# Stick-breaking attention by head pairs over two PSUM banks, with a reordered front and eight banks outside attention

### What does this kernel compute?

```python
def stick_breaking_attention(q, k, v):          # 8 heads of 64; blocks of 128 queries
    z = jnp.einsum('bqhd,bkhd->bhqk', qb, kb) * scale
    log_beta = jax.nn.log_sigmoid(z)
    log_keep = jnp.where(visible, jax.nn.log_sigmoid(-z), 0.0)
    tail = lax.cumsum(log_keep, axis=3, reverse=True) - log_keep
    a = jnp.where(visible, jnp.exp(log_beta + tail), 0.0)
    outs.append(jnp.einsum('bhqk,bkhd->bqhd', a, vb))

def reference(x, positions, ...):               # x (16, 2048, 1024)
    p = rmsnorm(x, g_mix) @ w_in
    q_sb, k_sb, v_sb, c_q, c_kv, k_rope = jnp.split(p, split_at, axis=-1)
    o_sb = stick_breaking_attention(q_sb, k_sb, v_sb)
    q = rmsnorm(c_q, g_cq) @ w_uq               # 8 latent heads, 64 + 32 rotary
    kv = rmsnorm(c_kv, g_ckv) @ w_ukv
    o_mla = mla_attention(q_nope, apply_rope(q_rope), k_nope, apply_rope(k_rope), v_mla)
    x = x + concat(rmsnorm(o_sb), rmsnorm(o_mla)) @ w_out
    u = causal_depthwise_conv(rmsnorm(x, g_ffn) @ w_up, conv_w, conv_b)   # width 3
    x = x + (silu(gate) * val) @ w_down         # 2816 wide
    return rmsnorm(x, g_final)
```

### Which lines change?

Both heads of a pair form one piece: two products into two adjacent banks, and one ScalarE instruction over both. Two bank pairs rotate. The carry is written to alternate buffers (a copy for newly visible columns in place of a cleared LKS). Steps run up to two pieces apart, and the weaving gets a slot "rest". Unit 0 has its own list, y_first, with both halves of its latent projections (y_mp) ahead of attention; the second sequence's tables move into unit 0's latent stage. Dense work ahead of BEFORE and after AFTER rotates over all eight banks. Removed lines are partly left out below.

```diff
-        return [(pair, hh, kb, max(0, (kb - 4 * T) * 128))
-                for pair in range(4) for kb in range(4 * T + 3, -1, -1) for hh in range(2)]
+        return [(pair, kb, max(0, (kb - 4 * T) * 128)) for pair in range(4) for kb in range(4 * T + 3, -1, -1)]
 
...
         n, p, d = u + 1, u - 1, u - 2
-        mp = y_mp(u)
+        mp = y_mp(u if u else -1)
...
...
                ("qh", p, 0), ("qk", n, 3), ("op", p, 6), ("hn", p, 0), ("qh", p, 1), ("op", p, 7), ("htr", p, 0),
                ("hn", p, 1), ("qh", p, 2), ("v", n, 0), ("htr", p, 1), ("hn", p, 2), ("qh", p, 3), ("v", n, 1),
                ("htr", p, 2), ("hn", p, 3), ("v", n, 2), ("htr", p, 3), ("v", n, 3), ("vstore", n, 0)]
-        return [it for it in st if 0 <= it[1] < NU and (it[0] != "tab" or it[1] == 0)]
+        return [it for it in st if 0 <= it[1] < NU]
+
+    def y_first():
+
+        mp = y_mp(0)
+        st = [("tab", 0, 0)] + [("xload", 0, i) for i in range(4)]
+        st += [("qn", 0, 0), ("qn", 0, 1), ("norm", 0, 0), ("tr", 0, 0), ("norm", 0, 1), ("qn", 0, 2), ("tr", 0, 1),
+               ("norm", 0, 2), ("qn", 0, 3), ("tr", 0, 2), ("norm", 0, 3), ("c", 0, 0), ("tr", 0, 3), ("c", 0, 1),
+               ("ctr", 0, 0), ("c", 0, 2), ("ctr", 0, 1), ("c", 0, 3), ("ctr", 0, 2), ("qk", 0, 4), ("ctr", 0, 3),
+               ("qk", 0, 5), ("krope", 0, 0), ("qk", 0, 6), ("qk", 0, 7), ("kstore", 0, 0)]
+        st += [("v", 0, i) for i in range(4)] + [("vstore", 0, 0)] + mp[:3]
+        for oc in range(4):
+            st += [("qk", 0, oc)] + mp[3 + 5 * oc:8 + 5 * oc]
+        return st + mp[23:]
 
     def woven(xs, ys):
...
         out = []
-        for t in range(len(p) + 4):
-            f = 512 - p[min(t, len(p) - 1)][3]
-            out += [("sa", u, t, f), ("sb", u, t, 3 * f)]
+        for t in range(len(p) + 2):
+            f = 512 - p[min(t, len(p) - 1)][2]
+            out += [("sa", u, t, f), ("sb", u, t, f), ("rest", u, t, 6 * f)]
         return out
...
 
-    ORDER = y_dense(-1)
+    ORDER = y_first()
+    BEFORE = len(ORDER)
     for u in range(NU):
         ORDER += woven(x_sb(u), y_dense(u))
-        ORDER += woven(x_ml(u), y_up(u - 1) if u >= 1 else [])
+        ORDER += woven(x_ml(u), y_up(u - 1) if u >= 1 else [("tab", 0, 1)])
+    AFTER = len(ORDER)
     ORDER += y_dense(NU) + y_up(NU - 1) + y_dense(NU + 1)
 
...
+    early = {}
 
     def ybank(key, takers=1):
+
         nonlocal ny
-        bk.use(key, 5 + ny % 3, takers)
+        bank = 5 + ny % 3 if BEFORE <= place < AFTER else ny % 8
+        if place < BEFORE:
+            early[bank] = key
+        bk.use(key, bank, takers)
         ny += 1
 
...
         o_ml = arena.take([128, 4, 512], BF16)
-        e_sb = [arena.take([128, 512], F32) for _ in range(2)]
-        sp_sb = [arena.take([128, 512], BF16) for _ in range(3)]
-        a_sb = [arena.take([128, 512], BF16) for _ in range(4)]
-        LKS = [arena.take([128, 512], BF16) for _ in range(4)]
+        e_sb = arena.take([128, 2, 512], F32)
+        sp_sb = [arena.take([128, 2, 512], BF16) for _ in range(2)]
+        a2_sb = [arena.take([128, 2, 512], BF16) for _ in range(2)]
+        a_sb = [a2_sb[i // 2][:, i % 2, :] for i in range(4)]
...
+        banks = [quad[:, i * 512:(i + 1) * 512] for i in range(4)]
+        banks += [es.enter_context(nc.psum_tensor("pb%d" % i, [128, 512], F32)) for i in range(4, 8)]
+        twin = {i: quad[:, i * 512:(i + 2) * 512].rearrange("p (a b) -> p a b", a=2) for i in (0, 2)}
         full = [sem("full%d" % i) for i in range(8)]
         free = [sem("free%d" % i) for i in range(8)]
...
                 if kind == "sa":
                     ps = SBP[T]
...
+                    s0, s1, s2 = lags(i, len(ps), 3)
                     if s0 is not None:
...
+                        pair, kb, ql = ps[s0]
                         kn = kv_no[(u, "s", pair)]
...
+                        fill((u, "z", s0))
+                        if u == 0 and s0 == 0:
+                            for bank in range(5):
+                                is_taken(pe, early[bank])
+                        if u and s0 == 0:
+                            last = len(MLP[(u - 1) % NT]) - 1
+                            for k in range(3):
+                                is_taken(pe, (u - 1, "mz", last - k))
+                            for h in (6, 7):
+                                is_taken(pe, (u - 1, "mo", h))
+                        p = twin[s0 % 2 * 2]
+                        if kb == 4 * T + 3:
                             pe.wait_ge(l_k[kn % 2], 16 * (kn // 2 + 1))
                             if pair == 0:
                                 for oc in range(4):
                                     is_taken(pe, (u, "qk", oc))
...
+                        for hh in range(2):
+                            ins = pe.matmul(p[:, hh, 0:512 - ql], lhsT=kslot[kn % 2][:, kb * 128:(kb + 1) * 128], rhs=Qz[u % 2][:, 2 * pair + hh, ql:512],
+                                            start=True, stop=kb < 4 * T, skip_group_check=True)
+                            if kb >= 4 * T:
+                                ins = pe.matmul(p[:, hh, 0:128], lhsT=ident, rhs=nstrict, start=False, stop=True, skip_group_check=True)
                         ins.then_inc(full[at[(u, "z", s0)][0]])
...
+                    if s1 is not None and ps[s1][1] < 4 * T + 3:
+                        pair, kb, ql = ps[s1]
+                        first_col = 128 if kb >= 4 * T else 0
+                        fill((u, "c", s1))
+                        p = twin[s1 % 2 * 2]
+                        pe.wait_ge(d_lks, lks_c.at[(u, s1 - 1)])
+                        for hh in range(2):
+                            pe.matmul(p[:, hh, first_col:512 - ql], lhsT=nones, rhs=carry[(sb_no[(u, s1)] - 1) % 2][:, hh, ql + first_col:512],
+                                      start=False, stop=False, skip_group_check=True)
                     if s2 is not None:
...
+                        pair, kb, ql = ps[s2]
+                        k = a_no[(u, "s", s2)]
                         kn = kv_no[(u, "s", pair)]
...
+                        opens = kb == 4 * T + 3
                         if opens:
                             fill((u, "o", pair))
                             pe.wait_ge(l_v[kn % 2], 16 * (kn // 2 + 1))
...
+                        wait_a(pe, u, "s", s2)
+                        for hh in range(2):
+                            for q in range(ql // 128, 4):
+                                last = kb == 0 and hh == 1 and q == 3
+                                ins = pe.matmul(banks[4][:, q * 128 + hh * 64:q * 128 + hh * 64 + 64], lhsT=a2_sb[k % 4 // 2][:, hh, q * 128 - ql:q * 128 - ql + 128],
+                                                rhs=vslot[kn % 2][:, kb * 128 + hh * 64:kb * 128 + hh * 64 + 64],
+                                                start=opens and hh == 0 and q == ql // 128, stop=last, skip_group_check=True)
+                        ins.then_inc(full[4] if kb == 0 else d_av)
+                elif kind == "sb":
+                    ps = SBP[T]
+                    s1 = lags(i, len(ps), 2)[1]
+                    if s1 is not None:
+                        pair, kb, ql = ps[s1]
+                        fill((u, "c", s1))
+                        p = twin[s1 % 2 * 2]
+                        wait_sp(pe, u, s1)
...
                 if kind == "sa":
                     ps = SBP[T]
...
+                    s0 = lags(i, len(ps), 1)[0]
+                    if s0 is not None:
+                        n = 512 - ps[s0][2]
+                        g = sb_no[(u, s0)]
+                        is_full(act, (u, "z", s0))
+                        if g >= 1:
+                            act.wait_ge(d_sp, g)
+                        act.activation(out=e_sb[:, :, 0:n], in_=twin[s0 % 2 * 2][:, :, 0:n], func=AF.Exp).then_inc(freed((u, "z", s0)))
                 elif kind == "sb":
                     ps = SBP[T]
...
+                    s0, s1 = lags(i, len(ps), 2)
+                    if s1 is not None:
+                        n = 512 - ps[s1][2]
+                        k = a_no[(u, "s", s1)]
+                        is_full(act, (u, "c", s1))
                         wait_av(act, k - 4)
...
+                        wait_av(act, k - 3)
+                        act.activation(out=a2_sb[k % 4 // 2][:, :, 0:n], in_=twin[s1 % 2 * 2][:, :, 0:n], func=AF.Exp).then_inc(freed((u, "c", s1)))
+                    if s0 is not None:
+                        n = 512 - ps[s0][2]
+                        g = sb_no[(u, s0)]
+                        is_taken(act, (u, "z", s0))
+                        if g >= 2:
+                            before = sb_list[g - 2]
+                            is_full(act, (before[0], "c", before[1]))
+                            if before in lks_c.at:
+                                act.wait_ge(d_lks, lks_c.at[before])
```

(119 more changed lines are left out.)

159 lines of the change are left out of this document (48 added, 111 removed).

### What did one profiled run look like?

One profiled execution on the slowest core, in us unless ns is written; L12 is line 12 of the kernel. 1 busy time (PEld: TensorE's weight loads), 2 busy tenths in 40 slices (PEclk: granted clock), 3 DMA queues, 4 the chain that ended last, 5 costly groups with the idle time before them and its releaser, 6 DMA issues.

```text
span 2839.1 us, 64388 instructions; the slowest of 8 cores (2808.2 to 2839.1 us)
## 1 busy us (share of the span) xinstructions
PE 2285.4 (80%) x17568; PEld 1397.2 (49%) x17568; DVE 1509.9 (53%) x3230; ACT 1850.2 (65%) x4367; POOL 306.3 (11%) x355
## 2 busy tenths in 40 slices
PE   1667667877889888898878787989889887898677
PEld 1334344445554565544654465546554454546425
DVE  2233335653557645466347734675557534574574
ACT  2365756565767888787555577677767888783432
POOL 1000001310002100022002200120002100021021
PEclk8887889989999999999999999999999999999899
DMA  5623437947434333243444344444334232243433
GB/s 136 148 82 104 101 87 159 203 118 176 131 115 136 108 106 135 85 128 115 130 152 133 106 136 133 149 136 127 130 105 139 75 111 99 79 128 108 147 105 112
DMA packets 121268, 348.80 MB, mean 123 GB/s; under 512 B 12000, under 2 KB 44512, under 8 KB 120928
## 3 DMA queue, kind: packets, MB, share of 16 engines
q1 hardware_dynamic: 114592, 319.65, 35.5%
q0 software_dynamic: 6336, 25.04, 5.5%
HBM read 308.92 MB, written 60.75 MB: 130 GB/s over the span
## 4 chain that ended last, share of the span: by engine, by line
PE 52%; DVE 12%; issue 12%; ACT 10%; DMA 10%; POOL 2%; ACTq 1%; DVEq 1%; SPq 0%; POOLq 0%
PE pb L748 12%; PE pb L758 11%; PE pb L737 4%; PE pb L693 3%; PE pb L633 3%; PE pb L586 3%; DVE arena L1183 3%; DVE arena L1184 2%; PE pb L601 2%; POOL arena L1252 2%; PE pb L604 2%; DMA b_up<-arena 2%; DVE arena L966 2%; PE pb L653 2%; DMA arena<-x 2%
## 5 line engine op out<-in xcount | busy, mean ns | idle before, releaser
L748 PE MATMUL pb<-arena 128*128 128x512 bf16 x2816 | 676.3, 384 | 50.4 <-DVE arena L1184 47.6
L966 DVE TENSOR_TENSOR arena<-arena 128x512 bf16<-128x512 bf16 (+8 forms) x1298 | 341.0, 281 | 175.4 <-ACT arena L890 65.1
L748 PEld LDWEIGHTS pb<-arena 128*128 128x128 bf16 x2816 | 257.7, 98 | 357.2 <-issue 99.8
L932 ACT ACTIVATE arena<-pb,arena 128x512 f32<-128x512 f32 x352 | 275.7, 783 | 233.5 <-POOL arena L1252 220.7
L808 ACT ACTIVATE arena<-pb 128x512 f32<-128x512 f32 (+3 forms) x640 | 345.0, 539 | 102.0 <-PE pb L589 67.0
L817 ACT ACTIVATE arena<-pb 128x512 bf16<-128x512 f32 (+3 forms) x640 | 346.7, 542 | 90.2 <-PE pb L617 87.4
L836 ACT ACTIVATE arena<-pb 128x512 bf16<-128x512 f32 (+3 forms) x640 | 315.5, 547 | 117.5 <-PE pb L636 59.6
L827 ACT ACTIVATE arena<-arena 128x512 bf16<-128x512 f32 (+3 forms) x640 | 369.4, 577 | 22.4 <-DVE arena L966 19.5
L1252 POOL TENSOR_TENSOR arena<-arena 128x512 bf16<-128x512 f32 x176 | 223.6, 1271 | 1450.4 <-DVE arena L1192 1450.2
L758 PE MATMUL pb<-arena 128*128 128x256 bf16 x2816 | 340.2, 281 | 33.9 <-POOL arena L1252 16.2
L1183 DVE SCALAR_TENSOR_TENSOR arena<-pb,arena 128x511 f32<-128x511 f32 x352 | 263.0, 747 | 182.9 <-ACT arena L936 152.4
(11 more groups left out here) (97 smaller groups left out, 2778.7 us busy)
## 6 DMA issues: line engine op xcount, KB each, us to landing
arena<-b_up SPq DMA_DIRECT2D x154, 512.0 KB, 3.9
arena<-b_dn SPq DMA_DIRECT2D x56, 704.0 KB, 5.0
arena<-x SPq DMA_DIRECT2D x64, 512.0 KB, 6.4
arena<-b_in SPq DMA_DIRECT2D x42, 512.0 KB, 5.1
out<-arena SPq DMA_DIRECT2D x32, 512.0 KB, 3.0
arena<-b_out SPq DMA_DIRECT2D x28, 512.0 KB, 4.7
arena<-w_up POOLq DMA_DIRECT2D x22, 512.0 KB, 8.8
b_up<-arena SPq DMA_DIRECT2D x22, 512.0 KB, 9.1
```

The costliest lines, as they stand in the source:

```text
L748: ins = pe.matmul(p[:], lhsT=wu[:, kc, part * 128:(part + 1) * 128], rhs=hF[:, kc, :], start=(kc == 0), stop=(kc == 7))
L966: return dve.tensor_tensor(out=out, in0=a, in1=b_, op=op)
```

### How long did it take before?

| what | before |
|---|---|
| median of 3 executions | 2841.23 us (2839.81 to 2853.49) |
| profiled execution | 2840.62 us |
| span of its slowest core (5) | 2839.1 us |
| TensorE busy (share of the span) | 2285.4 us (80%) |
| ScalarE busy | 1850.2 us (65%) |
| VectorE busy | 1509.9 us (53%) |
| GpSimd busy | 306.3 us (11%) |
| 0 to 150 us: TensorE, ScalarE, VectorE busy | 62.66, 45.51, 42.25 us |
| 950 to 1150 us (the fourth unit's stick-breaking stage) | 171.41, 169.19, 100.93 us |
| 2700 to 2790 us (the tail: the last up product) | 63.89, 35.66, 70.26 us |
| 2790 to 2840 us (the tail: the last down product) | 40.05, 7.50, 11.66 us |

### Did it help?

The edit cost 1.8% of the run time.

The changed kernel takes 2894.66 us (median of 4 runs, 2889.78 to 2909.52) against 2843.07 us, a ratio of 1.0182 with a 95% interval of 1.0159 to 1.0206. In some executions the cores of one die, or of both, run at a lower clock and several per cent longer; these are left out of every time and ratio here.

What follows compares the result with a forecast made beforehand. The prediction held that no single engine paces stick-breaking attention, TensorE and ScalarE passing PSUM banks back and forth. From 2841 us it took off 38 (front), 20 (attention) and 5 (tail), giving 2778 us, range 2735 to 2825.

Steps and rivals of the forecast that it cites:

- TensorE would have to shed idle time, and I count a net 20 us: Stick-breaking attention: fused ScalarE passes shrink the span only if TensorE idles less; net gain taken as 20 us.
- What a fused pass saves: ScalarE in stick-breaking attention: 1920 passes become 960 twice as wide, saving about 0.06 us each, at most 58 us.
- The front: Start of kernel: tables move into the wait for x, latent projections fill the first-keys gap, early x loads help; 38 us gained.
- The two gaps named: Front: TensorE idle 15 us while VectorE finishes rotary tables, 17.6 us while first keys are stored and loaded back.
- The tail: End of kernel: 5 us gained; VectorE is busy 70 of 90 us from 2700 us on, so eight banks free little.
- The other side that the prediction gave: Stick-breaking attention, two slots: dense items delay ScalarE 0.3 us in 320 steps, 96 us lost, giving 2894 us; slower: chance 0.06.
- 43 us gained elsewhere: Gains set against the slower case's 96 us loss; the forecast counted 38 us in the front and 5 us in the tail.

### Why was the prediction wrong?

**The main cause.** Attention by head pairs, with the weaving that belongs to it, is all of the loss: with the new front, tables and tail alone the kernel took 2833.97 us against 2837.94 before, and with pairs as well 2894.66. The loss is idle time of TensorE in front of the dense matmuls (projections and down product) that are woven between attention's steps. In the stick-breaking stages of units 1 to 7 that idle time rose from 135 to 257 us, while the idle time before attention's own matmuls fell from 160 to 115 and TensorE was busy for 20 us less: those stages took 56 us longer.

The wait has two parts. Single heads ran with ScalarE one and three pieces behind TensorE, on four banks. A pair fills two banks at once, so with the same four banks ScalarE takes its passes in the step in which TensorE makes their input, and its dense copies and norms, and VectorE's work behind them, queue behind attention passes of about 1 us each. Of the 122 us more, such passes fill 38 (0.5 us before, 39 after). The rest is mostly the dense items' own work on ScalarE (12 to 44 us) and VectorE (60 to 117), for which TensorE now waits inside one block of dense work per step.

That the distance matters is shown for single heads: with the short pipeline and nothing else changed they took 3087.13 us against 2842.44, and 311 us of TensorE's time went into waiting for one logarithm. In the pair kernel that same wait is only 9.7 us. So it is likely, and not shown, that the lost distance is what makes pairs slower; no pair kernel with the longer distance was run.

**"TensorE would have to shed idle time, and I count a net 20 us" of gain in attention: this step failed, in its sign.** TensorE's idle time in those stages rose from 295 to 372 us. The prediction looked at the wait that the trace before put first, TensorE's first product waiting for the second exponential to free its bank. Waits of that side did shrink, from 160 to 115 us for all of attention's matmuls. It also said that with two bank pairs in place of four banks TensorE may run ahead less, and that dense work comes in one block per step, and put no price on either: this is where 122 us of new waiting before dense matmuls came in. Reordering alone did not bring the time back. When the logarithm was moved behind the dense work, the wait before dense fell by 74 us and the wait before attention rose by 63; the kernel stayed at 1.018 times the one before. With half of the dense work moved between the two halves of a step it got slower, 2919.64 us.

**What a fused pass saves: right.** From 0.48 and 0.27 us between the starts of passes of 512 and 256 columns the prediction took 0.06 us a pass, at most 58 us over 960 passes. ScalarE's busy time fell by 54.8 us (1850.2 to 1795.4). No gain from it shows in the time; ScalarE had idle time to spare, 35% of the span before. The Trainium skill's page "ScalarE: Activation LUTs", section "What ACT_TABLE_LOAD costs", gives a pass with immediate operands 186 ns and 0.833 ns a column. The durations agree: 612 and 1039 ns by an estimate from it for 512 and 1024 columns, 610 and 1025 measured. By the measured durations the fusion would save 0.19 us a pass. But the starts of passes in a row lie 0.48 us apart where one lasts 0.61, so most of the fixed part overlaps and the distance between starts is the price to take.

**The front, "38 us": over-sized.** The first z product came 15 us earlier (121.2 to 106.3), and alone the front was worth nothing that could be measured: ratio 0.9988 (0.9973 to 1.0004). The two gaps named, 15 us for the tables and 17.6 us for the first keys, did go. But the tables, moved into the wait for x, ran beside GpSimd's fills: one VectorE instruction took 9.81 us, and TensorE's first transposes start at 33.26 us, not at 27.07. Unit 1's first x is loaded behind unit 0's latent stores, and TensorE waits 19.8 us for it a little later; the second sequence's tables moved into unit 0's latent stage, which takes 41.7 us, up from 34.3; TensorE waits there once for 7.5 us while ScalarE is at their sine passes. A hole between two transfers was filled, and the transfer behind it became the new limit.

**The tail, "5 us": nothing.** It took 255.5 us and takes 256.6. VectorE was busy for 70 of 90 us of the last up product before the change. With eight banks TensorE waits 20.4 us for GpSimd's last gates before the down product, where it waited 8.0: what it gains ahead of them it waits for there.

**The other side that the prediction gave, 2894 us, matched in time partly by luck.** It priced 0.3 us of ScalarE held up behind dense work in each of 320 steps, 96 us, against 43 us gained elsewhere. ScalarE is held up: its idle time before the first exponentials, almost all of it waiting for TensorE's first product, rose from 102.0 to 272.8 us, some 0.5 us a step. But an engine that waits need not cost time; TensorE's idle time grew by 77 us in the 304 steps of units 1 to 7, 0.25 us a step, and of the 43 us only 19 came. This side had six chances in a hundred. The diff showed that the five-step pipeline became three, and no row was read for what the extra steps paid for.

**What stays open** is how the 55 us divide between the missing distance and the longer step. One dense block per two pieces, in the kernel before with its long pipeline, cost 92 us by itself (2929.49 against 2837.94), mostly as waits of attention's matmuls (160 to 201 us), so one block in place of four portions is dear too. The two costs do not add: together with fused passes they come to less than either alone, and why is not shown. A pair kernel with a third pair of banks, which would give the distance back, was not tried; it would leave one bank for dense work. Two more things were not traced to a cause. The latent stages of units 1 to 7, which have no pairs, took 830.5 us in place of 820.3, and 828 to 831 in every kernel with pairs. And TensorE spent more of the stick-breaking stages at its lower clock (see the end); what that cost is not separated here.

### What carries over to other kernels?

Before fusing two passes of one engine, ask how many pieces each engine is ahead of the next, and whether the buffers still allow that afterwards: a pass twice as wide needs twice the banks for the same distance. A saving on an engine that has idle time left may be worth nothing, as here, and a kernel can get slower while every engine does less. When waits only change places under each new order, suspect the depth before the order, and test it by changing the depth alone. And when a hole in the front is filled, read what the transfer behind it waits for.

### What did the runs show of the hardware?

- VectorE's clamp of 128x256 values took 9.81 us in the front, where the same instruction takes 0.29 us at 26.75 us; GpSimd's fills of 7.00 and 1.87 us ran beside it from 14.46 to 23.24 us. So the early tables cost VectorE 9.5 us more than planned. The Trainium skill's page "SBUF — State Buffer", section "SBUF: two separate sides", says that VectorE, in its two-port modes, and GpSimd share a pair of ports that whichever starts first holds for a whole instruction. The trace fits: the clamp started at 13.58 us, when GpSimd was already at work issuing transfers (13.42 to 14.49), and ended with the last fill. Which mode the clamp ran in, no run here shows.
- TensorE's granted clock was lower for longer in the kernels that waited more. In one stretch of the changed kernel it was busy for 0.84 us of 4, and in the next 3 us the granted clock was 0.50, the 1.2 GHz level; three 128x384 products took 1.12 us there and 0.65 us at 1941.65, at 2.4 GHz:

```profile
1929.00:1933.00 4.00, 0.84 (x10) 0.50 (x8) 1.16 (x8) 3.14 (x6) 0.00 (x0) 0.99 0.00 0
1933.00:1936.00 3.00, 2.46 (x8) 1.02 (x8) 1.63 (x5) 0.00 (x0) 0.29 (x1) 0.50 0.00 0
```

(Columns: stretch, its length, busy time of TensorE, of its weight loads, of VectorE, ScalarE and GpSimd, clock, DMA share, GB/s.) Over the stick-breaking stages of units 1 to 7 the time at that level rose from 199 to 283 us (added up from the clock records, medians of cores). It was 230 to 316 us in every run here whose idle time there was longer than before the change, but not in the order of their idle time: the pair kernel with spread weaving idled 410 us and had 243, the changed kernel 372 and 283. TensorE's busy time did not rise with it (1196 to 1176 us), so what the lower clock cost is not shown.
